# Placing the attention's score products two units at a time, with two PSUM banks lent by the projections' ring

## The diff under test

The score products of units u and u + 1 are issued one behind the other, at the even u. Those of the odd unit are written to banks 4 and 5 in place of 0 and 1. From the third v projection of the second half to the last output projection of the first half the ring has banks 6 and 7 alone, and a projection waits for the one two places before it; behind that the ring has its four banks again. The exponentials that the scores wait for are those of the unit two before. VectorE's, ScalarE's and GpSimd's orders stay as they are.

```diff
+def ring_bank(r):
+    if r < R_QKV + QKV_UNITS + 2:
+        return 4 + r % 4
+    return 6 + r % 2 if r < R_O + O_UNITS else 4 + (r + 2) % 4
+
+def ring_before(r):
+    before = [n for n in range(r) if ring_bank(n) == ring_bank(r)]
+    return RING + before[-1] + 1 if before else 1
+
+def score_bank(u, s):
+    return 4 * (u % 2) + s
...
-                pe.wait_ge(ring_free, r + 1)
+                pe.wait_ge(ring_free, ring_before(r))
...
-                three_passes(banks[4 + r % RING][:, 0:KV_DIM],
+                three_passes(banks[ring_bank(r)][:, 0:KV_DIM],
...
-                if u >= 1:
-                    pe.wait_ge(exp_done, 2 * u)
+                if u >= 2:
+                    pe.wait_ge(exp_done, 2 * (u - 1))
...
-                                mm = pe.matmul(banks[s][:, col:col + P], lhs,
+                                mm = pe.matmul(banks[score_bank(u, s)][:, col:col + P], lhs,
                                                k_T[rows, i, 64 * (c - 1):64 * (c + 1)], start=True, stop=True)
...
             for u in range(8):
-                scores(u)
+                if u % 2 == 0:
+                    scores(u)
+                    scores(u + 1)
...
             for u in range(8, 16):
-                scores(u)
+                if u % 2 == 0:
+                    scores(u)
+                    scores(u + 1)
```

More of the change, by code:

```diff
@@ L776, in qk_unit @@
                     pe.wait_ge(proj_ready, S_QKV + 12 * half + j + 1)
-                    pe.wait_ge(ring_free, r + 1)
+                    pe.wait_ge(ring_free, ring_before(r))
                 ks = range(KD) if part is None else range(4 * part, 4 * part + 4)
-                mm = three_passes(banks[4 + r % RING][:, :], columns(QKV_SLOT[j % 3], half, ks),
+                mm = three_passes(banks[ring_bank(r)][:, :], columns(QKV_SLOT[j % 3], half, ks),
                                   part != 1, part != 0)
@@ L793, in o_unit @@
                 pe.wait_ge(o_ready, 8 * half + 4 * heads + j + 1)
-                pe.wait_ge(ring_free, r + 1)
-                three_passes(banks[4 + r % RING][:, :],
+                pe.wait_ge(ring_free, ring_before(r))
+                three_passes(banks[ring_bank(r)][:, :],
                              [((hT[:, half, 0, 4 * heads + f, rows], hT[:, half, 1, 4 * heads + f, rows]),
@@ L818, in scores @@
                                 for n in range(2):
-                                    mm = pe.matmul(banks[s][:, col + 64 * n:col + 64 * n + 64], lhs,
+                                    mm = pe.matmul(banks[score_bank(u, s)][:, col + 64 * n:col + 64 * n + 64], lhs,
                                                    k_T[rows, i, 0:64], start=True, stop=True)
                             else:
-                                mm = pe.matmul(banks[s][:, col:col + P], lhs,
+                                mm = pe.matmul(banks[score_bank(u, s)][:, col:col + P], lhs,
                                                k_T[rows, i, 64 * (c - 1):64 * (c + 1)], start=True, stop=True)
@@ L1210, in exps @@
                         lo = 64 if n in first else 0
-                        act.activation(probs[:, b % 4, n, lo:], banks[s][:, n * P + lo:(n + 1) * P], ACT.Exp,
+                        act.activation(probs[:, b % 4, n, lo:], banks[score_bank(u, s)][:, n * P + lo:(n + 1) * P], ACT.Exp,
                                        bias=soft[:, NEG_MAX, b % 4, n:n + 1],
@@ L1752, in take_v @@
                 dve.wait_ge(ring_full, r + 1)
-                dve.tensor_tensor(v_at[:, 2 * (4 * half + j) + 1, :], banks[4 + r % RING][:, 0:KV_DIM],
+                dve.tensor_tensor(v_at[:, 2 * (4 * half + j) + 1, :], banks[ring_bank(r)][:, 0:KV_DIM],
                                   v_bias[:, :], ALU.add).then_inc(ring_free, 1)
@@ L1760, in take_qk @@
                 dve.wait_ge(ring_full, r + 1)
-                src = banks[4 + r % RING][:, :]
+                src = banks[ring_bank(r)][:, :]
                 if kind == "k":
@@ L1817, in maxima @@
                     dve.wait_ge(scores_done, b + 1)
-                    step(dve.tensor_reduce(soft[:, TOP, b % 4, :], banks[s][:, :].rearrange("p (j k) -> p j k", j=4),
+                    step(dve.tensor_reduce(soft[:, TOP, b % 4, :], banks[score_bank(u, s)][:, :].rearrange("p (j k) -> p j k", j=4),
                                            AX.X, ALU.max, negate=True))
@@ L1866, in add_o @@
                 cols = x_res[:, 4 * half + n % 4, dh * HALF:(dh + 1) * HALF]
-                dve.scalar_tensor_tensor(out=cols, in0=banks[4 + r % RING][:, :], scalar=1.0, in1=cols,
+                dve.scalar_tensor_tensor(out=cols, in0=banks[ring_bank(r)][:, :], scalar=1.0, in1=cols,
                                          op0=ALU.mult, op1=ALU.add).then_inc(ring_free, 1)
```

## What the kernel has to compute

```python
qkv = h @ w_qkv + b_qkv
q, k, v = jnp.split(qkv, [Q_DIM, Q_DIM + KV_DIM], axis=-1)
...
kb, vb = band(k), band(v)          # previous chunk and own chunk
scores = jnp.einsum('bcqkgd,bcskd->bckgqs', q, kb).astype(jnp.float32) * scale
scores = jnp.where(valid, scores, -jnp.inf)
probs = jax.nn.softmax(jnp.concatenate([scores, sink], axis=-1), axis=-1)[..., :-1]
o = jnp.einsum('bckgqs,bcskd->bcqkgd', probs.astype(v.dtype), vb)
return o.reshape(bsz, seq, Q_DIM) @ w_o + b_o
```

## Baseline

| | before |
|---|---|
| measured time | 1596.16 us |
| span of the profiled execution | 1594.2 us |
| TensorE (PE) busy | 1573.1 us, 99% |
| VectorE (DVE) busy | 1054.3 us, 66% |
| ScalarE (ACT) busy | 688.0 us, 43% |
| TensorE in the chain that ended last | 95% |
| TensorE's recorded waits from 690 to 880 us | 0.6 us |

### One profiled run, no edit

How to read it: one execution, slowest core, us unless ns; L and a number is a source line. 1 busy time by engine, 2 the same in 40 slices (tenths; PEclk the granted TensorE clock), 3 DMA queues, 4 the chain that set the end, 5 groups by cost and what they waited for, 6 DMA issues and landing times.

```text
span 1594.2 us, 21762 instructions
## 1 busy us (share of the span) xinstructions
PE 1573.1 (99%) x7432; PEld 1310.2 (82%) x7432; DVE 1054.3 (66%) x1811; ACT 688.0 (43%) x1422; POOL 58.9 (4%) x52
## 2 busy tenths in 40 slices
PE   6999999999999999999999999999999999999998
PEld 5888888888888888888888888888888888888886
DVE  7965556565468755953678777766555555497666
ACT  7433333333244444633566655433333333344454
POOL 0000000000000000050222100000000000000000
PEclk9999999999999999999999999999999999999999
DMA  5343222222485333443222422332333332874343
GB/s 175 112 138 120 99 99 99 99 99 99 152 329 186 112 95 97 126 102 83 53 55 66 161 91 80 112 119 99 99 111 115 114 111 73 299 244 137 94 133 119
DMA packets 157735, 195.59 MB, mean 123 GB/s; under 512 B 43617, under 2 KB 96993, under 8 KB 157665
## 3 DMA queue, kind: packets, MB, share of 16 engines
q1 hardware_dynamic: 157520, 194.42, 37.8%
q10 hardware_dynamic: 144, 0.26, 0.0%
HBM read 145.89 MB, written 48.76 MB: 122 GB/s over the span
## 4 chain that ended last, share of the span: by engine, by line
PE 95%; DVE 2%; DMA 1%; ACT 1%; issue 1%; SPq 0%; DVEq 0%; ACTq 0%
PE bank L601 92%; PE bank L822 1%; PE bank L836 1%; DMA stage_u<-in_ffn_w_up 1%; PE bank L631 1%; PE bank L750 0%; DVE hn L1390 0%; DVE raw L1506 0%; DMA a_raw<-hidden_forms 0%; ACT forms L939 0%; DVE slot L1454 0%; DVE forms L1427 0%; ACT x_res L945 0%; ACT slot L966 0%; DVE w L1362 0%
## 5 line engine op out<-in xcount | busy, mean ns | idle before, releaser
L601 PE MATMUL bank<-forms,slot 128*128 128x512 f32 x3744 | 852.1, 389 | 0.7 <-DVE forms L1427 0.3
L601 PEld LDWEIGHTS bank<-forms,slot 128*128 128x128 f32 x3744 | 701.8, 188 | 147.4 <-issue 1.4
L601 PE MATMUL bank<-b_ring,a_ring 128*128 128x512 f32 x1848 | 420.6, 389 | 0.1
L601 PEld LDWEIGHTS bank<-b_ring,a_ring 128*128 128x128 f32 x1848 | 346.5, 188 | 72.3 <-DVE b_ring L1558 0.5
L1002 ACT ACTIVATE buf<-bank 128x512 f32<-128x512 f32 x120 | 71.5, 598 | 333.9 <-PE bank L601 332.7
L1523 DVE TENSOR_TENSOR buf<-buf,bank 128x512 f32<-128x512 f32 x120 | 82.1, 686 | 181.9 <-PE bank L601 94.3
L1020 ACT ACTIVATE a_ring<-a_raw 128x512 fp32r<-128x512 f32 x154 | 97.0, 630 | 211.0 <-DMA a_raw<-hidden_forms 211.0
L1555 DVE TENSOR_TENSOR a_ring<-a_raw,a_ring 128x512 fp32r<-128x512 f32 x154 | 106.2, 689 | 108.8 <-ACT a_ring L1020 108.7
L601 PE MATMUL bank<-w,hT 128*128 128x512 f32 (+1 forms) x576 | 116.9, 358 | 0.6 <-DVE w L1362 0.6
L601 PE MATMUL bank<-hT,w 128*128 128x512 f32 x480 | 114.3, 394 | 0.0
L601 PEld LDWEIGHTS bank<-w,hT 128*128 128x128 f32 x576 | 93.6, 189 | 15.8 <-DVE w L1362 0.8
(11 more groups left out here) (126 smaller groups left out, 1177.8 us busy)
## 6 DMA issues: line engine op xcount, KB each, us to landing
a_raw<-hidden_forms SPq DMA_DIRECT2D x154, 256.0 KB, 2.7
hidden_forms<-buf SPq DMA_DIRECT2D x148, 256.0 KB, 2.1
stage_g<-in_ffn_w_gate SPq DMA_DIRECT2D x22, 1024.0 KB, 5.5
stage_u<-in_ffn_w_up SPq DMA_DIRECT2D x22, 1024.0 KB, 7.9
down_w<-in_ffn_w_down SPq DMA_DIRECT2D x16, 1024.0 KB, 9.0
x_res<-in_x SPq DMA_DIRECT2D x16, 512.0 KB, 8.2
stage_qkv<-in_attn_w_qkv SPq DMA_DIRECT2D x32, 256.0 KB, 3.7
stage_o<-in_attn_w_o SPq DMA_DIRECT2D x64, 128.0 KB, 2.9
```

What stands on the lines that cost most here:

```text
L601: mm = pe.matmul(psum, lhs, rhs, start=(first and n == 0 and v == 0), stop=(last and n == len(parts) - 1 and v == 2), skip_group_check=True)
```

## Measured

The edit hardly moved the run time (+0.17%).

With the change the kernel takes 1598.94 us (median of 20 runs, 1598.58 to 1599.6) against 1596.19 us before (20 runs): 2.75 us more, a ratio of 1.0017 with a 95% interval of 1.0011 to 1.0023. It is slower, as forecast; the forecast was 1600.6 us, so the loss was put at 4.4 us where it is 2.75 us.

What follows compares the result with a forecast made beforehand. TensorE was taken to bound the attention. First pair -0.14 us, three pairs at +0.6 and four at +0.86 sum to +5.1 us, or +3.7 without resumption; forecast 1600.6 us, range 1597.2 to 1602.4.

Steps and rivals of the forecast that it cites:

- The chain ends where it did: Odd unit's chain from output subtraction over maxima and exponentials to both copies of turned probabilities still ends at 815.02.
- The ring of two banks costs nothing: Projection results in two banks: each taken within a few us, its bank wanted 9 us later, so no cost.
- What a pair saves without waiting: TensorE's scores: odd unit loses 1.09 us, even unit pays 0.95 us; about 0.14 us saved per pair, 1.1 us over eight.
- What the wait costs: TensorE before the second half's first product with v: waits 0.53 us in three pairs, 0.80 us in four.
- resuming: TensorE restarting with a weight load after each wait: 0.2 us on top, an estimate.
- The sum: Over eight pairs in the attention: +5.1 us, or +3.7 us without the resumption.
- the likeliest class: Whole kernel's time: slower by over 0.2%, given a chance of 0.73.
- The rival: Attention softmax runs ahead as much as TensorE, nothing waits, only saved switches remain: 1594.9 us; no chance of its own given.

## Review

### Why the prediction was right in its cause and too high in its size

**The main cause.** Standing the odd unit's scores a unit earlier doesn't let its softmax start earlier, because VectorE, in program order, first subtracts the output of two units back and only then takes the maxima. The copies of the turned probabilities of the unit before stand behind the odd unit's exponentials in ScalarE's order, so they come no earlier either. TensorE, with no scores to make in the odd unit, reaches its products with v early and waits for these copies: seven recorded waits of 0.44 us, one in each pair of units but the first. With the maxima alone moved ahead of that subtraction in odd units, the same change took 1592.92 us in place of 1598.94 us, and the seven waits were gone; in the kernel without the change the same reordering saved nothing (1596.75 us against 1596.12 us). By the differences of the traces a pair would have saved 0.40 us, 3.2 us in all eight; the waits cost 0.86 us in each of seven pairs, 6.0 us, and what is then left is a hold-up of 0.27 us in the first; a wait of the kernel before that is gone gave back 0.67 us, and a new one in the last pair cost 0.18 us. Together that is 2.6 us, of 2.75 us measured.

**The chain ends where it did: right.** The prediction said that the stretch from the subtraction to the low copies would keep its length behind the previous output. It did in the first half of the attention, where the projections of q and k run: 5.33 us before and after. In the later half it did not, as told below.

**The ring of two banks costs nothing: right.** With the ring cut to two banks and the scores left in their places the kernel took 1596.15 us against 1596.12 us, with no wait for a bank.

**What a pair saves without waiting: too small.** The sum took 1.09 us for the odd unit's removed scores and 0.95 us for those added behind the even unit's, 0.14 us a pair. With the wait removed, by taking the maxima first, a pair took 17.80 us in place of 18.20 us: 0.40 us. The prediction counted the score products and not what it costs to enter and to leave them. Sixteen more behind the even unit's sixteen cost 0.90 us (1.99 us from the first scores to the projection with 32, 1.09 us with 16). A visit left out, that is the odd unit's sixteen with the change to them and back, is worth 1.30 us in the rows: the way from the first product with v to the projection falls from 2.62 to 1.43 us, and from there to the next product with v from about 6.5 to 6.39 us. In the starts one sees it too: with whole-height tiles a product starts 0.12 us behind a product of v, a score product of half height 0.20 us. The Trainium skill's page "TensorEngine Tiling (Array Packing)", section "Key Properties", says that changing the tiling mode drains TensorE; the trace agrees in that a visit costs more than its products, these 0.08 us on entering and 0.11 us behind it, but no run shows that draining is the reason. In the first pair the forecast of -0.14 us came out (-0.13 us) by luck: if 0.40 us were saved there as in the others, a hold-up that stands in no record took 0.27 us of it; its first product with v starts as close behind the copies as where a wait is recorded.

**What the wait costs: a wrong split, and mis-sized in the later half.** The prediction put 0.53 us and 0.2 us for resuming in the first half, and 0.80 and 0.2 us in the later one. Measured, as the odd unit's stretch from projection to next scores with and without the wait, is 0.86 us (8.77 against 7.91 us) in the first half. The product that the prediction looked at, the first of the second pair of heads, comes 0.76 us later, since TensorE is early by 1.30 and not 1.09 us against a slack of 0.56 us; resuming costs the other 0.10 us. The 0.21 us that the forecast missed in the odd unit's scores are missed in the wait too and cancel. These pairs lose 0.46 us, where 0.59 us were forecast: what is left is mainly the resumption, 0.10 for 0.2 us, and the even unit's scores, 0.90 for 0.95 us. In the later half, beside the output projections, the wait costs about the same, the pair taking 18.65 against 17.79 us. The later half is not worse, because the copies came late there before for another reason: VectorE waited 0.40 us for the output projection that it adds within the chain. TensorE's earlier arrival brings that projection earlier, and the chain shrinks from 5.65 to 5.32 us. The step that failed was to hold the end of the chain fixed while one of its own inputs came from the engine that was sped up: 0.86 us net were forecast for each of four pairs, and 0.46 us were measured where nothing else changed.

**One wait of before was left out of the sum.** Where the output projections begin, TensorE had waited 0.59 us for a low part of a weight. In that pair, the fifth, that wait is gone and the change gains 0.21 us instead of losing 0.46 us.

**The sum.** Expected were -0.14 us for the first pair, +0.6 us for three and +0.86 us for four, 5.1 us, or 3.7 us without the resumption, and 4.4 us between the two were forecast; the pairs measured -0.13, three times about +0.46, then -0.21, +0.46, +0.47 and +0.64 us, together 2.61 us. The direction and the range held; the likeliest class, over 0.2% slower, did not, since 2.75 us are 0.17%. The further 0.18 us of the last pair are a wait of a projection for the low part of a weight, 0.23 us by the records, which VectorE makes behind the late copies.

**The rival.** That the softmax would run ahead with the scores, for 1594.9 us, was wrong for the change as made. (Its own saving of 1.1 us leads to 1595.0 us.) It describes what happens once VectorE's order allows it, and understated it: 1592.92 us.

### What to carry to other kernels

Issuing one engine's work earlier helps only as far as the next engine's program order lets it use the result early: follow the consumer's instruction order back to what it stands behind, and see whether that moves too. A stage that is taken out of one unit and added to another shifts arrivals, so look at the slack of every wait in the unit that becomes shorter; here it was 0.56 us, from the copies' end to the product that reads them, against a shift of 1.3 us. When extending a chain from the old trace, subtract first the waits in it that end on the engine which the change makes earlier.

### What the hardware showed that I had not expected

A short wait cost about twice what was recorded: 0.44 us in the records and 0.86 us on the clock. The first product with v starts 6.99 us behind the projection's start where it starts 6.39 us behind it without the wait, 0.60 us later. The Trainium skill's page "Perfetto Trace Analysis", section "Tensor Engine Instruction (MATMUL, LD_WEIGHTS)", says that the reported end of a matmul is computed and not observed; that fits a recorded idle time that is smaller than the delay of the starts, 0.44 us against 0.60 us, and starts are the safer measure. Without the wait that product starts 0.16 us before the reported end of the matmul ahead of it, and idle time is counted only from that end.

The other 0.26 us lie behind that product: from it to the next scores 1.78 us pass instead of 1.52 us. The first product of the second pair of heads starts at 807.96 us, right behind the end of its copies at 807.91 us and 0.76 us later than without the wait, and no record shows that it waited; the last 0.10 us lie behind it. In the first pair of units the hold-up stands in no record at all. In the rows the weight load of the product after the wait starts only at 807.42 us, 0.03 us ahead of it, where without the wait it is loaded 0.22 us ahead.
